# Hybrid attention and pooling layer: buffers inherit waits by byte overlap, and the gate blocks run one further ahead

**Trace summary.** One profiled execution on the slowest core, in us unless ns is written; L12 is line 12 of the kernel. 1 busy time (PEld: TensorE's weight loads), 2 busy tenths in 40 slices (PEclk: granted clock), 3 DMA queues, 4 the chain that ended last, 5 costly groups with the idle time before them and its releaser, 6 DMA issues.

```text
span 1596.5 us, 27008 instructions; the slowest of 8 cores (1585.9 to 1596.5 us)
## 1 busy us (share of the span) xinstructions
PE 1548.8 (97%) x10200; PEld 936.4 (59%) x10200; DVE 637.1 (40%) x835; ACT 604.2 (38%) x989; POOL 86.9 (5%) x168
## 2 busy tenths in 40 slices
PE   5799999999999999999999999999999999999998
PEld 4555667847784757748746874856544444444443
DVE  4578815046524535544155514455521111112221
ACT  4366625354434554446253434543631111111000
POOL 0000000000000000000000000000000111000000
PEclk9899999999999999999999999999999999999999
DMA  8698442113222133241124231143535555542883
GB/s 211 184 217 223 115 87 49 28 34 68 53 41 45 36 65 66 46 82 34 27 49 70 38 53 34 34 80 66 123 67 99 97 97 104 93 79 41 198 211 119
DMA packets 42929, 138.04 MB, mean 86 GB/s; under 512 B 7025, under 2 KB 8049, under 8 KB 39537
## 3 DMA queue, kind: packets, MB, share of 16 engines
q0 software_dynamic: 23552, 85.58, 32.2%
q1 hardware_dynamic: 14498, 42.29, 8.2%
q10 hardware_dynamic: 4752, 8.44, 1.8%
HBM read 206.86 MB, written 10.49 MB: 136 GB/s over the span
## 4 chain that ended last, share of the span: by engine, by line
PE 91%; DMA 4%; DVE 2%; ACT 2%; issue 1%; DVEq 0%; ACTq 0%; SPq 0%
PE p_pp L462 76%; PE p_pnd L462 6%; PE p_psc L462 5%; PE p_pS L462 4%; DMA s_xt<-xh 2%; DMA pt_spill<-s_pt 2%; DVE s_ub L473 1%; DVE s_xn L477 1%; ACT s_rr L466 1%; PE p_pnd L567 1%; ACT s_jk L544 0%; ACT s_xn L544 0%; DVE s_pt L477 0%; ACT s_hTh L470 0%; DVE s_rr L473 0%
## 5 line engine op out<-in xcount | busy, mean ns | idle before, releaser
L462 PE MATMUL p_pp<-s_hTo,s_wr 128*128 128x512 bf16 (+4 forms) x3616 | 766.8, 366 | 15.9 <-DMA s_wr<-w_in 6.6
L462 PEld LDWEIGHTS p_pp<-s_hTo,s_wr 128*128 128x128 bf16 x3616 | 344.3, 99 | 374.1 <-issue 22.8
L477 DVE SCALAR_TENSOR_TENSOR s_kS<-p_pp,s_cst,s_rr 128x512 bf16<-128x512 f32 (+1 forms) x96 | 94.7, 986 | 279.6 <-ACT s_rr L466 276.9
L462 PE MATMUL p_pp<-s_wr,s_hTo 128*128 128x256 bf16 x1536 | 176.6, 274 | 0.0
L462 PEld LDWEIGHTS p_pp<-s_wr,s_hTo 128*128 128x128 bf16 x1536 | 161.2, 119 | 7.2
L462 PE MATMUL p_pp<-s_wr,s_hTh 128*128 128x256 bf16 x1344 | 161.2, 275 | 3.5 <-ACT s_vSb L470 3.5
L462 PE MATMUL p_pp<-s_hTh,s_wr 128*128 128x512 bf16 (+1 forms) x768 | 155.1, 352 | 0.0
L466 ACT ACTIVATE s_rr<-p_pS 128x512 f32<-128x512 f32 x144 | 83.6, 580 | 181.8 <-PE p_pS L462 175.8
L462 PEld LDWEIGHTS p_pp<-s_wr,s_hTh 128*128 128x128 bf16 x1344 | 145.8, 137 | 6.5 <-issue 3.7
L466 ACT ACTIVATE s_rr<-s_rr 128x512 f32<-128x512 f32 x208 | 128.5, 618 | 19.0
L485 POOL DMA_DIRECT2D s_wr<-w_in x128 | 67.6, 529 | 1230.9 <-PE p_pp L462 767.3
(11 more groups left out here) (75 smaller groups left out, 1204.4 us busy)
## 6 DMA issues: line engine op xcount, KB each, us to landing
s_wr<-w_in POOLq DMA_DIRECT2D x128, 512.0 KB, 6.0
s_xt<-xh SPq DMA_DIRECT2D x23, 1024.0 KB, 10.9
s_wr<-w_y POOLq DMA_DIRECT2D x16, 512.0 KB, 6.1
s_wo<-w_out POOLq DMA_DIRECT2D x16, 512.0 KB, 8.3
s_xr<-xh ACTq DMA_DIRECT2D x32, 256.0 KB, 6.6
out<-s_ob SPq DMA_DIRECT2D x32, 256.0 KB, 5.0
pt_spill<-s_pt SPq DMA_DIRECT2D x8, 256.0 KB, 6.8
s_pT<-pt_spill SPq DMA_DIRECT2D x1, 2048.0 KB, 12.0
```

Of the source, the lines that this page charges most:

```text
L462: S.op("pe", lambda t: t.matmul(out, lhsT=lhsT, rhs=rhs, start=start, stop=stop), reads=reads, writes=writes, cost=n / 2400.0 + 0.0025)
L477: S.op("dve", lambda v: v.scalar_tensor_tensor(out=out, in0=in0, scalar=scalar, in1=in1, op0=op0, op1=op1), reads=reads, writes=writes, co ...
```

**Old kernel.**

| what | value |
|---|---|
| time, median | 1598.46 us |
| time of the profiled execution | 1598.04 us |
| span of its slowest core | 1596.5 us |
| spans of the 8 cores | 1585.9 to 1596.5 us |
| granted clock of the cores | 0.991 to 0.996 |
| PE busy | 1548.8 us (97%) |
| DVE, ACT busy | 637.1 us (40%), 604.2 us (38%) |
| issue of `s_pt` spills to landing, median | 6.8 us |
| loads of a weight block `s_wr`, median | 6.0 us |

**Task.**

```python
h = rms_norm(x, norm_gain)                       # (2, 4096, 2048)
proj = einsum('bsd,de->bse', h, w_in)            # 16384 columns
q, k, v, z_attn, u_pool, z_pool, gates = split(proj)
q, k = rms_norm per head, partial rope
for g, (window, dilation) in enumerate(((128, 1), (512, 4), (2048, 16))):
    o_g, lse_g = dilated_window_attention(q, k, v, window, dilation)
attn = sum over g of softmax(lse)[g] * o_g
y_attn = (attn * silu(z_attn)) @ w_branch_attn
pool = concat(((causal_mean(u_g, ksz) - u_g) @ pool_maps[g])) * pool_scale
y_pool = (pool * silu(z_pool)) @ w_branch_pool
g_attn, g_pool = split(sigmoid(gates + b_gates))
x = x + (g_attn * y_attn + g_pool * y_pool) @ w_out
```

**Modification.**

`place` now records the byte range of every buffer. An attention buffer inherits only from those old buffers whose range overlaps its own, where it inherited from all of them. The third gate block is put in before `TK.drain`, and from then on the gate block that follows merge `db` is `db + 3`, where it was `db + 2`. The rings `tga` and `tgp` that hold the gates keep three buffers each.

```diff
@@ place
+            span[name] = (at, at + nbytes)
             return nc.alloc_sbuf_tensor_at("s_" + name, shape, dt, offset=at)
@@ before the attention units
-        p1 = xt.B + xn.B + [B_gb] + B_ua + B_ub + ptr.B
-        for b in B_kS + B_qS + B_vS + rot.B + B_rot2 + E.B + B_ND:
-            inherit(b, p1)
+        nx = len(xt_t)
+        old = ([(f"xt{i}", xt.B[i]) for i in range(nx)] + [("xt2", B_x8), ("xt0", B_x8), ("xn0", xn.B[0]), ("xn1", xn.B[1]), ("gb", B_gb)]
+               + [("ua0", B_ua[0]), ("ua1", B_ua[1]), ("ub0", B_ub[0]), ("pt0", ptr.B[0]), ("pt1", ptr.B[1])])
+        new = ([(f"kS{i}", B_kS[i]) for i in range(2)] + [(f"qS{i}", B_qS[i]) for i in range(2)]
+               + [("vSb", B_vS[0]), ("vSc", B_vS[1])] + [(f"rot{i}", rot.B[i]) for i in range(2)]
+               + [(f"rot{i}", B_rot2[i]) for i in range(2)] + [(f"E{i}", E.B[i]) for i in range(3)]
+               + [(f"ND{i}", B_ND[i]) for i in range(2)])
+        for nn, nb in new:
+            for on, ob_ in old:
+                if span[nn][0] < span[on][1] and span[on][0] < span[nn][1]:
+                    inherit(nb, [ob_])
@@ gates and merges
         proj_z(6)
         gates(1)
         proj_z(7)
+        gates(2)
         TK.drain()
@@
         for db in range(KC):
             merge(db)
-            if db + 2 < KC:
-                gates(db + 2)
+            if db + 3 < KC:
+                gates(db + 3)
             if db >= 2 and pieces:
                 load_wo(*pieces.pop(0))
```

More of the change, by code:

```diff
@@ L325, in build_program @@
         pos = [base]
+        span = {}
         def place(name, shape, dt, at=None):
```

**Forecast.** TensorE, busy for 97% of the span, was taken to bound the kernel. Gains of 3.5 + 2.6 + 2.4 = 8.5 us gave a forecast of 1590 us, between 1585 and 1596 us.

**Outcome.** Run time stayed within half a per cent, down by 0.46%.

The kernel after the change takes 1589.49 us (median of 9 runs, the lowest 1586.23) against 1598.26 us: a ratio of 0.9954, 95% interval 0.9941 to 0.9966. Of 1598.26 us it is a gain of 7.4 us, between 5.4 and 9.4.

What follows compares the result with a forecast made beforehand.

Steps and rivals of the forecast that it cites:

- TensorE's wait for this copy: First value projection: TensorE's single 3.5 us wait for the ScalarE copy into s_vSb goes.
- The clock behind it: Matmuls behind the s_vSb gap, at granted clock 0.50 then 0.75, lost 1.6 and 1.0 us; these 2.6 us go.
- The wait at the first merge: First merge: TensorE's 2.4 us wait for s_aT goes, as 64 more matmuls cover the last silu chain.
- The sum: Whole kernel: 3.5 + 2.6 + 2.4 = 8.5 us gained, 0.5% of the time.
- The way to a slower kernel: 13 gate blocks following merges: evictions wait behind the 1.23 us addition, TensorE some 1.2 us each; about 1606 us, held unlikely.

**Why the prediction was right.**

**The main cause.** The first writer of `s_vSb`, a ScalarE copy out of PSUM, waited 10.88 us for a DMA that spilled a buffer at other addresses. With three PSUM banks in turn TensorE could go on for three groups and then stood still, 2.3 to 4.7 us on the eight cores, and behind that its granted clock was 0.50 for a while on each of them. With the byte test the stage from the first value projection to the key projection takes 24.41 us on all eight cores, where it took 28.55 to 31.95 us. With this single wait put back in the changed kernel it takes 29.51 us (median) again, and the kernel 1595.26 us; with the byte test alone and the gate blocks left where they were the kernel took 1590.69 us against 1598.74 us.

**TensorE's wait for this copy, forecast at 3.5 us.** It is gone on every core, and the core read for it lay in the middle of the eight. On that core TensorE's idle time in this stage fell from 3.48 us to nothing.

**The clock behind it, forecast at 2.6 us.** The mechanism held. When 16 matmuls that nobody needs filled the gap, the 16 behind it took 1.74 us instead of 3.37. The size was that of one core: the stage's time less 24.41 us and less the wait gives 1.6 to 1.8 us on six cores and 2.9 us on two, one of them the core that was read. On that core the forecast was 0.3 us short, 0.2 us of it because two of the 34 matmuls counted in the second slow stretch only reach over its edges: the 32 that lie in it lost 1.2 us, not 1.0. The Trainium skill's page "TensorE: Matmul & The Clock Gate", Part 1, has TensorE's gate pass half of the clock's pulses, or all, by how busy the array has lately been; this trace agrees, with a granted clock of 0.50 (1.2 GHz) behind the gap and 1.00 (2.4 GHz) before it and after.

**The wait at the first merge, forecast at 2.4 us.** It is gone: the third gate block covers the last silu chain, which now ends at 1170.4 us while the merge begins at 1180.3. Here a part was missing from the sum. On the core that was read, the clock stayed at 1.00 behind this gap; on four of the other seven it fell, and the same 2.36 us gap cost 1.7 us more. The stage of the gates, merges and output became shorter by 2.6 to 3.1 us on the four cores whose clock had stayed and by 3.9 to 4.5 us on the other four, which makes 3.4 us in the median and not 2.4. That four cores were hit is partly the luck of the profiled execution before: in each of the two other kernels that have this wait it was one of eight. On core 1 before the change (timeline, then windows with the granted clock behind the busy times):

```profile
1170.33 0.38 PE L462 MATMUL p_psc<-s_aT,s_wr 128*128 128x512 bf16 x1 [2.36 <-DVE s_aT L473]
1170.54 3.20 PE L462 MATMUL p_pnd<-s_pT,s_wr 128*128 128x512 bf16 x8
...
1170.70:1173.74 3.04, 3.04 (x10) 1.13 (x8) 0.69 (x1) 0.00 (x0) 0.00 (x0) 0.54 0.22 44
1173.74:1175.84 2.10, 2.10 (x9) 0.83 (x8) 0.69 (x1) 0.00 (x0) 0.00 (x0) 0.85 0.01 4
1175.84:1177.57 1.73, 1.73 (x10) 0.78 (x8) 0.69 (x1) 0.00 (x0) 0.00 (x0) 1.00 0.00 0
```

Three groups of eight matmuls of one shape, one behind the other: 3.04 us at a clock of 0.54, 2.10 at 0.85, 1.73 at 1.00.

**The sum.** 3.5 + 2.6 + 2.4 = 8.5 us was forecast. The two stages gave 5.2 + 3.4 = 8.5 us by the medians of the cores; that the total agrees is partly luck, because terms that were read from one core were off in opposite directions: 6.1 us forecast for the first stage against 5.2, 2.4 us for the second against 3.4. On the core that was read they gave 6.4 + 2.6 = 9.0 us. The measured ratio is worth 7.4 us (5.4 to 9.4).

**The way to a slower kernel,** gate evictions held by the addition that reads the same buffers, did not happen. In the first such block the addition ended 1.5 us before the eviction began, and the eviction was waiting for its own matmuls. With the gate blocks moved alone no core shows a wait for them, and the kernel took 1594.61 us against 1598.74 us.

**What stays open.** The ratio was 0.9951 with the byte test alone and 0.9976 with the gate blocks moved alone; these would multiply to 0.9927, and the whole gave 0.9954. By time the whole change (1589.49 us) can't be told from the byte test alone (1590.69 us). By stages each part shortens its own stage: the byte test by 5.2 us, and the gate blocks by 3.4 us against the kernel before but by 2.7 us (437.84 to 435.17) on top of the byte test, where the clock had fallen behind the wait on one core alone. The rest of the difference may lie in what the change does not touch; no run settles it. In the profiled execution of the whole change the granted clock was 0.81 for a while in the input stage of every core, and once more on cores 4 to 7 in the attention units though TensorE was busy (on core 5 from 682 to 686 us); these units took 0.7 us longer in the median than before. On the slowest core, core 3, the one new wait is 1.2 us for `s_qS`: VectorE had stood 2.72 us for a small rotary transfer, one of whose issues took 1.59 us on SyncE, where the kernel before took 0.53. And the input stage ends anywhere from 184 to 198 us by core and run, so that the slowest core's time resolves a microsecond or two poorly.

**What to carry to other kernels.**

When a buffer is laid over older ones, let its first writer wait only for what shares its bytes; a catch-all wait ties the first instruction of the new stage to the slowest transfer of the old one. Price an idle gap of TensorE with the slow matmuls behind it, and read it on all cores, since the cost behind one and the same gap varies. Where a stage begins with a consumer of a long chain on other engines, moving independent matmuls that are needed anyway in front of it covers the chain; here three buffers were deep enough for it, and no core waited for them.

**What the runs showed of the hardware.**

- **The same gap lowers the clock on some cores and not on others.** The wait of 2.36 us at the first merge occurs on all eight cores of the kernel before, of the one with the byte test alone and of the one with the gap filled. On 18 of these 24 the stretch behind it, to the next projection, took 5.4 us; on 6 it took 7.1 us. The matmuls ahead of it are the same on each. No run here shows what decides it. The Trainium skill's page "TensorE: Matmul & The Clock Gate", Part 1, says of the slow matmuls at a kernel's start that their number varies from run to run; here it varies in that way behind a gap in the middle of a kernel, from core to core.
- **Matmuls of no use hold the clock.** 16 of them in 3.46 us kept the granted clock at 1.00 on all eight cores through a wait behind which it fell to 0.50 on all eight cores of the kernel before, and on seven of eight in each of two other kernels with that wait. The 16 matmuls behind it took 1.74 us instead of 3.37.
